# Encoder block on eight cores: a quarter of the pooling projection of six chunks is computed in the last two attention tiles, with residual loads and output stores reordered

### Which function is being tuned?

```python
h = rms_norm(x, norm_g)                     # x: meta tokens and sequence, 1024 wide
proj = h @ w_in                             # 1024 x 6144
u, g_pool, q, k, v, g_na = split(proj)      # 1024 columns each
pool_out = pool_mixer(u, w_pool, pool_scale) * silu(g_pool)   # windowed means 2/4/8/16, then 256x256 maps
na_out = neighborhood_attention(q, k, v, rpb, meta_bias) * silu(g_na)   # 8 rows x 16 columns, 16 heads of 64
y = rms_norm(x + concatenate([pool_out, na_out]) @ w_out, final_g)
```

### What does the change do?

Groups 6 and 7 (the last 128 tokens) of z of chunks 4 to 9 leave their attention tiles and go to tiles 12 and 13; the last 128 columns of h of these chunks are fetched again into the h buffers for that. The h of chunk c + 2 is fetched after group 5 of such a chunk. The first load of the output stage is issued later in tile 13. The residual x of a tile is requested three tiles ahead, and the first three, with the final gain, ahead of the transposed loads of the attention output. The attention outputs of tiles 9 to 12 are stored through GpSimd's queue.

```diff
             def p3_out(ci):
                 for j in range(nt):
                     t = t0 + j
-                    xr = st3['xrc'] % 3; st3['xrc'] += 1
-                    S.op('sync', lambda e, xr=xr, t=t: e.dma_start(out=XR[xr][:], in_=xall[t * 128:(t + 1) * 128, :]),
-                         writes=[('XR', xr)], dma=('XR', xr))
+                    xr = t % 3
...
+                    if t + 3 < NMAIN:
+                        p3_res(t + 3)
...
                 for t in range(5, 11):
-                    FILL[t] = zg(t - 1) + qg(t)
-                FILL[11] = zg(10, 0, 5) + qg(11)
-                FILL[12] = zg(10, 5) + zg(11, 0, 3)
-                FILL[13] = zg(11, 3)
+                    FILL[t] = zg(t - 1, 0, 6) + qg(t)
+                FILL[11] = zg(10, 0, 6) + qg(11)
+                FILL[12] = zg(10, 6) + zg(11) + zg(9, 6)
+                FILL[13] = [f for c in (8, 7, 6, 5, 4) for f in zg(c, 6)]
+
+                back = {9: (0, 0), 8: (0, 1), 7: (0, 2), 6: (0, 3), 5: (1, 0), 4: (1, 1)}
+
+                def p2_reload(c):
+                    b, k = back[c]
+                    S.op('sync', lambda e: e.dma_start(out=HT2[b][:, :, k * 128:(k + 1) * 128], in_=hT_d[c][:, :, 384:512]),
+                         reads=[('hT_d', c)], writes=[('HT2_', b, k)], dma=('HT2q', b, k), over=[('HT2_', b)])
...
-                    src = HTm if c == NCH else HT2[c % 2]
+                    src, p, res = HT2[c % 2], j, ('HT2_', c % 2)
+                    if c == NCH:
+                        src, res = HTm, 'HTm'
+                    elif c in back and j == 3:
+                        src, p, res = HT2[back[c][0]], back[c][1], ('HT2_',) + back[c]
...
-                        if g == 7 and c < NCH:
+                        if c < 10 and g == (5 if c in back else 7):
                             p2_load(c + 2)
+                        if c in (10, 11) and g == 7:
+                            for q in back:
+                                if back[q][0] == c % 2:
+                                    p2_reload(q)
...
-                        late.append(lambda: S.op('sync', lambda e: e.dma_start(
+                        late.append(lambda: S.op('gpsimd' if 9 <= t < 13 else 'sync', lambda e: e.dma_start(
                             out=at_d[t0:t0 + n * 4, :].rearrange('(r c) f -> r c f', c=64)[:, 16 * s:16 * s + 16, :], in_=ATT[at][0:n, :]),
...
                     if t == NTL - 1 and s == 0 and G == 1:
                         p3_weights(range(0, 6))
+                    if t == NTL - 1 and s == 2 and G == 0:
                         p3_load(0, 'gpsimd')
...
         if True:
+            for t in range(3):
+                p3_res(t)
+            S.op('sync', lambda e: e.dma_start(out=fgb[:], in_=fgb_d), writes=['fgb'], dma='c6b')
             p3_at(0)
             p3_weights(range(6, 12))
-            S.op('sync', lambda e: e.dma_start(out=fgb[:], in_=fgb_d), writes=['fgb'], dma='c6b')
```

More of the change, by code:

```diff
@@ L69, in heirs, with op @@
         return [q for q, m in self.owned.items() if self.place[m][2] < ph and self.place[m][0] < z and a < self.place[m][1]]
-    def op(self, eng, fn, reads=(), writes=(), dma=None, after=()):
+    def op(self, eng, fn, reads=(), writes=(), dma=None, after=(), over=()):
         o = Op()
@@ L95, in op @@
             add(self.lastw.get(r))
+        for r in over:
+            add(self.lastw.get(r))
+            for d in self.readers.get(r, {}).values():
+                add(d)
         for r in writes:
@@ L311, in windows @@
                 return out
-            st3 = dict(pbk=0, tcount=0, xrc=0, ycount=0)
+            st3 = dict(pbk=0, tcount=0, ycount=0)
             def nextbank():
@@ L415, in p3_gates, with p3_res @@
                          reads=[('SG', ts), ('AB', cs, fc)], writes=[('MIX', 8 + fc)])
+            def p3_res(t):
+                S.op('sync', lambda e: e.dma_start(out=XR[t % 3][:], in_=xall[t * 128:(t + 1) * 128, :]),
+                     writes=[('XR', t % 3)], dma=('XR', t % 3))
             def p3_out(ci):
@@ L906, in p2_zmm @@
                     pb = qstate[key]
-                    src = HTm if c == NCH else HT2[c % 2]
+                    src, p, res = HT2[c % 2], j, ('HT2_', c % 2)
[3 more added lines that the diff above has]
+                        src, p, res = HT2[back[c][0]], back[c][1], ('HT2_',) + back[c]
                     S.op('tensor', lambda e: e.matmul(
-                        banks[pb][:, :], src[:, kc, j * 128:(j + 1) * 128], Wz[:, kc, cg * 512:(cg + 1) * 512],
+                        banks[pb][:, :], src[:, kc, p * 128:(p + 1) * 128], Wz[:, kc, cg * 512:(cg + 1) * 512],
                         start=(kc == 0), stop=(kc == KC - 1)),
-                         reads=['HTm' if c == NCH else ('HT2_', c % 2), 'Wz'], writes=[PS(pb)])
+                         reads=[res, 'Wz'], writes=[PS(pb)])
                     if kc == KC - 1:
@@ L1114, in unit_end @@
                         p3_weights(range(0, 6))
+                    if t == NTL - 1 and s == 2 and G == 0:
+                        assert all(f[1] in (4, 5) for f in run['fill'])
                         p3_load(0, 'gpsimd')
```

### What did one profiled run look like?

The page is one execution under the profiler, slowest core; times in us unless marked ns, Lnnn a source line. Parts: engine busy times, 40 slices in busy tenths (PEclk is TensorE's granted clock), DMA queues, the critical chain, the costliest instruction groups (busy, mean ns, idle before and its releaser), DMA issues.

```text
span 1771.5 us, 39313 instructions; the slowest of 8 cores (1756.9 to 1771.5 us)
## 1 busy us (share of the span) xinstructions
PE 1697.0 (96%) x13906; PEld 875.6 (49%) x13906; DVE 1001.9 (57%) x1907; ACT 821.2 (46%) x1219; POOL 114.7 (6%) x186
## 2 busy tenths in 40 slices
PE   7799999999999999999999889899999999999998
PEld 3344544444455555555555554344444444444443
DVE  3354544442466675666667665456655566556654
ACT  3356666331266765677666662223333233323332
POOL 1011021111100000000000110000000000000000
PEclk9899999999999999999999999899999999999999
DMA  9689778653555566666533448853466336642421
GB/s 249 228 221 291 228 238 240 199 169 137 171 138 156 147 177 177 150 185 180 148 108 107 151 133 235 217 140 102 105 173 173 100 92 154 173 138 98 111 95 60
DMA packets 157446, 287.63 MB, mean 162 GB/s; under 512 B 63235, under 2 KB 85251, under 8 KB 148679
## 3 DMA queue, kind: packets, MB, share of 16 engines
q1 hardware_dynamic: 106103, 157.66, 31.3%
q0 software_dynamic: 34880, 91.46, 18.8%
q10 hardware_dynamic: 16272, 35.99, 6.6%
HBM read 193.33 MB, written 100.90 MB: 166 GB/s over the span
## 4 chain that ended last, share of the span: by engine, by line
PE 79%; DMA 6%; ACT 4%; issue 4%; SPq 3%; DVE 3%; ACTq 0%; DVEq 0%; POOL 0%; POOLq 0%
PE bankpair L427 17%; PE bankpair L403 9%; PE bankpair L612 8%; PE bankpair L889 8%; PE bankpair L580 8%; PE bankpair L376 8%; PE bankpair L908 8%; PE bankpair L1016 4%; PE bankpair L985 4%; ACT sb_PT L991 2%; DMA at_s<-sb_ATT 2%; DMA sb_XSG<-xt 1%; SPq L471 1%; SPq L350 1%; PE bankpair L1004 1%
## 5 line engine op out<-in xcount | busy, mean ns | idle before, releaser
L991 ACT ACTIVATE sb_PT<-bankpair 128x1024 bf16<-128x1024 f32 (+1 forms) x368 | 318.9, 921 | 162.7 <-PE bankpair L985 105.8
L427 PE MATMUL bankpair<-sb_Wo,sb_MIX 128*128 128x512 bf16 x1536 | 333.6, 379 | 0.0
L427 PEld LDWEIGHTS bankpair<-sb_Wo,sb_MIX 128*128 128x128 bf16 x1536 | 150.2, 98 | 181.5 <-issue 0.7
L997 DVE TENSOR_TENSOR sb_PT<-sb_PT,sb_FT 128x1024 bf16<-128x1024 bf16 (+1 forms) x264 | 175.4, 667 | 114.0 <-ACT sb_PT L991 111.5
L908 PE MATMUL bankpair<-sb_Wz,sb_HT 128*128 128x512 bf16 x768 | 201.3, 386 | 3.6 <-ACT sb_PM L934 2.8
L580 PE MATMUL bankpair<-sb_HT,sb_Wk 128*128 128x512 bf16 (+1 forms) x832 | 191.2, 385 | 8.3 <-ACT sb_Wk L215 3.9
L889 PE MATMUL bankpair<-sb_HT,sb_Wq 128*128 128x512 bf16 x768 | 191.8, 380 | 1.9 <-DVE sb_QT L213 1.7
L376 PE MATMUL bankpair<-sb_HT,sb_Wg 128*128 128x512 bf16 x768 | 186.4, 387 | 5.9 <-DVE sb_Y L430 4.7
L612 PE MATMUL bankpair<-sb_Wv,sb_HT 128*128 128x512 bf16 x816 | 184.0, 379 | 0.0
L433 ACT ACTIVATE sb_junk<-sb_Y 128x1024 bf16<-128x1024 f32 x48 | 50.7, 1056 | 273.4 <-DVE sb_Y L430 273.4
L403 PE MATMUL bankpair<-sb_HT,sb_Wg 128*128 128x512 bf16 x768 | 167.7, 379 | 0.0
(11 more groups left out here) (103 smaller groups left out, 1707.2 us busy)
## 6 DMA issues: line engine op xcount, KB each, us to landing
sb_X<-xall SPq DMA_DIRECT2D x51, 512.0 KB, 6.6
sb_XR<-xall SPq DMA_DIRECT2D x48, 512.0 KB, 5.2
y<-sb_O POOLq DMA_DIRECT2D x48, 512.0 KB, 4.9
sb_HT<-hT_s SPq DMA_DIRECT2D x23, 1024.0 KB, 6.7
sb_KR<-kT_s SPq DMA_DIRECT2D x14, 1024.0 KB, 7.7
sb_UW<-u_s SPq DMA_DIRECT2D x54, 256.0 KB, 7.7
kT_s<-sb_KTs POOLq DMA_DIRECT2D x13, 1024.0 KB, 5.0
v_s<-sb_Vs POOLq DMA_DIRECT2D x49, 260.0 KB, 3.6
```

The lines of the kernel that those rows point to most:

```text
L427: S.op('tensor', lambda e, po=po, kc=kc, cg=cg, j=j: e.matmul(banks[po][:, :], MIX[:, kc, j * 128:(j + 1) * 128], Wo[kc // 4][:, kc % 4, c ...
L991: S.op('scalar', lambda e: e.activation(out=PT[ps][0:nk, bi, :, 0:n].rearrange('p (a b) q -> p a b q', a=2), in_=bank2[sp][0:nk, :].rearra ...
L997: S.op('vector', lambda e: e.tensor_tensor(out=PT[ps][0:nk, bi, :, 0:n], in0=PT[ps][0:nk, bi, :, 0:n], in1=bl['E'](hs), op=ALU.mult), read ...
```

### What were the times without the change?

| | |
|---|---|
| median of 3 runs | 1771.95 us (1765.36 to 1772.95) |
| profiled execution | 1772.99 us |
| its span on the slowest core | 1771.5 us (cores: 1756.9 to 1771.5) |
| TensorE (PE) busy | 1697.0 us, 96% |
| VectorE (DVE) busy | 1001.9 us, 57% |
| ScalarE (ACT) busy | 821.2 us, 46% |
| moved by DMA | 287.63 MB, mean 162 GB/s |

### Faster or slower?

The kernel now needs 0.51% less time.

The kernel takes 1761.00 us (median of 16 runs) against 1769.27 us before (16 runs): a ratio of 0.9949, 95% interval 0.9933 to 0.9965. The profiled execution took 1761.12 us with a span of 1759.6 us on its slowest core, core 0 (core 3 before); the mean span of the eight cores went from 1762.5 to 1754.1 us. Some executions run longer, with the cores of one die at a lower granted clock (1909.27 us was one of these 16, at 0.89 to 0.90); the medians in this document count them, while the ratios and the mean spans over several executions leave them out, so where a median and a ratio disagree the ratio is the one to read.

What follows compares the result with a forecast made beforehand. TensorE was taken as the bound where the change acts. From 1772 us, 13 for groups moved into idle time and 9 for the earlier residual were subtracted and 3 of new wait added: 1753 us, range 1742 to 1767.

Steps and rivals of the forecast that it cites:

- Moving groups into idle time: Late attention stage, tiles 12 and 13: eleven moved projection groups fill TensorE's idle time, 11 us of idle and 2 of clock.
- The residual ahead of the transposes: First output tile: with the residual requested before the transposes, 9 of TensorE's 10 us lost there come back.
- New wait for h and u at the start of the output stage: Chunk 0's h and u, requested halfway through tile 13 on GpSimd's queue behind the weights: 3 us of new wait charged.
- The strongest other way: Output stage start: weights, h and u land some 25 us late, TensorE restarts at half clock, about 1780 us; slower: 0.07.

### Why was the prediction right in direction and too large in size?

The forecast was 1753 us, 19 below the 1772 it started from; measured were 1761.0 against 1769.3 us, 8 to 9 less (ratio 0.9949, interval 0.9933 to 0.9965). The forecast added up two gains, 13 us from projection groups moved into TensorE's idle time late in the attention stage and 9 us from residual loads requested earlier at the start of the output stage, and charged 3 us of new wait.

The main cause of the measured outcome: the first gain came in part, and the second did not come. Of the twelve chunks of the output stage, the early residual loads took 5.9 us off the second (chunk 1, 63.0 to 57.1 us, means of eight cores) and put 6.2 us on the first (chunk 0, 57.7 to 63.9), since the transposed loads of the attention output now stand behind them on the same queue. With that order alone turned round, both chunks took 57 to 59 us and the kernel 1756.7 and 1756.2 us, in two experiments. The gain that is left lies, by the traces, in the attention stage: TensorE has work in tiles 12 and 13, the last two of that stage, and tiles 5 to 13 take 8.3 us less in the one profiled execution of each kernel. That this stage gained is shown, how much is not, as follows.

**Moving groups into idle time, forecast at 13 us: right in kind, 3.4 to 8.3 by the traces.** Twelve groups of 1.73 us leave tiles 5 to 10; these shrink by 17.4 us instead of 20.8 (means of eight cores). Tile 6 alone went from 46.6 to 43.1 us and tile 10 from 46.9 to 43.6, two groups each, so the price of a group holds. Tiles 7 and 8 together gave only 2.8 of 6.9 us; why was not traced. Tile 11 grew by 1.2 us, tile 12 by 2.5 and tile 13 by 5.4: 19.0 us of work cost 7.9. So about 11 us were absorbed, where 13 were counted on (11 of idle time and 2 of clock). In 980 to 1020 us TensorE was busy 33.7 of 40 us before at a clock of 0.96, and is busy 39.0 at 1.00.

Each of these numbers compares one execution with one other, and the profiled execution of the kernel before was a long one: its cores' mean span is 1762.5 us, where 31 others average 1758.7 (1754.1 and 1752.1 for the changed kernel). The kernel before with the residual loads alone moved runs the same attention stage, and there tiles 5 to 13 took 397.8 us instead of 402.7; read against it, the changed kernel's 394.4 gives 3.4 us. The direction holds in every comparison: all four kernels that have the moved groups and request the output stage's weights after tile 12's stores took 392.0 to 394.4 us there. Over all executions the mean span of the changed kernel is 6.6 us below that of the kernel before.

**The residual ahead of the transposes, forecast at 9 us: the step that failed.** In the kernel before, VectorE's add of the first output tile waited 16.9 us for the residual on the slowest core, which cost TensorE 10 us at the start of chunk 1; requesting the residual ahead of the transposed loads was to give 9 of them back. That step looked at the waiter and not at what else the same queue owed. The size was also read from the slowest core: there chunk 1 took 67.1 us, 10 above an undisturbed chunk, but the mean over the cores was 63.0, so 5.9 us were there to win. Chunk 1 did fall to 57.1 us on every core. Chunk 0 rose from 57.7 to 63.9. Its attention gates multiply by the transposed attention output, whose eight loads now follow 2 MB of residual and gain on the same queue; VectorE waited 4.4 to 7.4 us for them on all eight cores, and the gates came late; TensorE was busy 7.20 of 10 us in 1085 to 1095 us, and in the next 10 us its granted clock was 0.68, so it ran in part at the lower of its two levels, half of full speed. With only the order turned round, the transposes first and the residual behind them, both chunks took 57 to 59 us on all cores of two executions, and the kernel took 1756.7 and 1756.2 us, ratios 0.9937 and 0.9920. The residual arrived in time from there as well: in the first of these executions the transposes are needed some 20 us into the stage and the residual some 34 us, and its first tile landed 29 to 32 us in.

The trace shows the loads of one queue going out in the order of request. The Trainium skill, page "DMA: Bandwidth & Descriptors", section "Queues, rings and completion order", says the same of the descriptors of one issuing engine on each DMA engine: they are consumed in ring order; the trace agrees as far as landings show it. Behind the residual the gain, requested at 1064.21 us, landed after 20.5 us, at 1084.7, and the first transposed load, requested at 1073.12, after 12.20 us, at 1085.3; on all eight cores that load landed 0.6 to 2.1 us after the gain. The row of the gain:

```profile
sb_fgb<-fgb SPq DMA_DIRECT2D x1, 512.0 KB, 20.5
```

**New wait for h and u at the start of the output stage, forecast at 3 us: not there.** The 1 MB of h landed in 9.6 us instead of 13.2 (8.9 to 11.0 over the cores, 10.6 to 13.4 before), and TensorE's waits around the start of the stage name neither h nor u on any core. What did come later were the weights, and that cost had another address: with the residual ahead, chunk 0 took 60.6 and 61.0 us in the two kernels with early weights (the residual loads alone; all of the change but GpSimd's stores), and 63.9 and 65.6 in the two with late ones (the changed kernel; the one with 61.0 us, its weights held back). Between 61.0 and 65.6 nothing but the weights' request differs.

**The stores through GpSimd, which the prediction gave no price.** They are what makes the moved groups pay: in the two kernels without them tiles 5 to 13 took 396.0 and 399.6 us, no clear gain on 397.8 and 402.7 without the moved groups. With the moved groups alone (and all stores on the sync queue) the kernel took 1767.95 us, ratio 0.9985: tile 12 grew from 38.8 to 46.1 us. With all of the change but these stores it took 1764.3 us, ratio 0.9969, with tile 12 at 46.7. Not the stores' own queue does it but what they hold back: in GpSimd's in-order queue the weights of the output stage cannot be requested before the stores of tile 12. With the stores back on the sync queue and the weights held until then, tile 12 took 41.4 us, as in the changed kernel (41.3); the kernel's ratio was 0.9965, since chunk 0 lost what tile 12 won. Requested early, 2 MB of weights share the DMA engines with the reloads of h in tile 12; four reloads then took 13.06 us to issue instead of 5.26, and the next attention store waited behind them. That weights and reloads were requested by different engines did not keep them apart. The Trainium skill, same page, section "Issuing engines are not separate DMA queues", says so in general: DMAs of all issuing engines run on the same 16 engines and interleave; the 13.06 and 5.26 us agree.

**The strongest other way, weights, h and u so late that the time rises to 1780 us, did not happen:** no wait of TensorE names them, and the output stage from chunk 1 on runs at 57.1 us a chunk.

Open is how the gain splits. The residual loads alone, added to the kernel before, brought a ratio of 0.9966 (0.9954 to 0.9978), 6 us, though the chunks 0 and 1 of the profiled executions show 3.0; all of the change brought 0.9949 (0.9933 to 0.9965), and the moved groups alone 0.9985. So the traces put the whole gain into the attention stage, while the times of the kernels give the residual loads, taken alone, the larger part. All of the change without the early residual loads was not run. Open is also where half of the gain in tiles 7 and 8 went.

In all kernels the transposes of chunk 0 are issued only after the last attention store has landed (13.81 us on the chain after the change), although they read rows stored much earlier. The kernel's helper makes it so: a load waits for the count that the stores' semaphore has reached when the load is written down, and by then the last stores are in that count. Taking that wait away was not tried.

### What carries over to other kernels?

When a load is moved ahead to end a wait, list what it now stands in front of on its queue and when each of these is needed: order a queue by need, here transposes (about 20 us into the stage) before residual (about 34 us). Size a stall from all cores, not from the slowest one of one execution, which showed 10 us here where the mean had 5.9, and set a gain read from two traces against the times of more executions: two traces of the same attention program differed by 4.9 us. And filling idle time with compute works only if the loads that compute brings along do not meet a burst that nobody needs yet: weights requested some 80 us ahead of their use cost 5 us in the tile they fell into.

### What did the runs show of the hardware that was not expected?

Requesting a DMA can itself hold up the queue that requests it: issuing four 256 KB loads took the sync queue 5.26 us with no weights under way and 13.06 us while 2 MB of weights, requested by another engine, were. An attention store of 128 KB took 13.81 us to land at the end of the attention stage, and the first transposed load behind the residual 12.20 us, on the chain of waits after the change:

```profile
1059.19 13.81 DMA at_s<-sb_ATT
...
1073.12 12.20 DMA sb_AB<-at_s
```

The median of the 24 transposed loads from 1040 to 1160 us is 4.4 us.
